# Mixing stage: scaling moved to ScalarE and block ends reordered; gate-spreading stage: one-hot rows built from digits, in groups of 8 tokens

**Profiler page.** The page is one execution under the profiler, slowest core; times in us unless marked ns, Lnnn a source line. Parts: engine busy times, 40 slices in busy tenths (PEclk is TensorE's granted clock), DMA queues, the critical chain, the costliest instruction groups (busy, mean ns, idle before and its releaser), DMA issues.

```text
span 3451.2 us, 53134 instructions
## 1 busy us (share of the span) xinstructions
PE 3081.7 (89%) x18363; PEld 2675.2 (78%) x18363; DVE 2788.3 (81%) x5480; ACT 822.0 (24%) x1131; POOL 1137.1 (33%) x1145
## 2 busy tenths in 40 slices
PE   7999999689979277569999999999999999999998
PEld 5776666568768155459998998999899899989997
DVE  3445555328899999769999998999999899999964
ACT  2222222112111033212222222222222222222232
POOL 0000000000000155435545554555555455555500
PEclk9999999799989699979999999999999999999999
DMA  6000002311100036599889988988999899899941
GB/s 212 19 18 18 18 19 88 113 49 49 41 33 13 1 97 194 154 332 322 318 307 326 321 318 305 325 318 304 326 323 320 302 322 320 303 331 322 324 146 62
DMA packets 283189, 693.07 MB, mean 201 GB/s; under 512 B 26696, under 2 KB 111948, under 8 KB 283088
## 3 DMA queue, kind: packets, MB, share of 16 engines
q0 software_dynamic: 112896, 411.09, 34.2%
q1 hardware_dynamic: 167888, 272.60, 22.3%
q10 hardware_dynamic: 2304, 8.39, 0.7%
HBM read 633.28 MB, written 58.72 MB: 201 GB/s over the span
## 4 chain that ended last, share of the span: by engine, by line
PE 43%; DVE 9%; issue 3%; ACT 1%; DMA 0%; DVEq 0%; ACTq 0%; SPq 0%; PEldq 0%
PE ob L1289 20%; PE pj L1270 20%; PE tr L1260 3%; DVE xg L1424 2%; DVE xo L1451 2%; DVE ring L1417 2%; DVE dt_lo L1429 1%; DVE up_lo L1439 1%; DMA fg<-in_final_g 0%; DVE pr L1435 0%; DVE s_lo L1444 0%; DVE xo L1544 0%; DVE done L1506 0%; ACT L1352 0%; ACT done L1378 0%
## 5 line engine op out<-in xcount | busy, mean ns | idle before, releaser
L1236 POOL DMA_INDIRECT ring<-in_peer_down,rows x384 | 477.4, 1243 | 536.5 <-DVE ring L1417 215.0
L1236 POOL DMA_INDIRECT ring<-in_peer_up,rows x384 | 473.9, 1234 | 351.0 <-DVE xg L1424 162.1
L1289 PE MATMUL ob<-up_hi,s_hi 128*128 128x512 f32 x1300 | 509.3, 392 | 19.8 <-DVE xo L1451 19.8
L1289 PE MATMUL ob<-up_lo,s_hi 128*128 128x512 f32 x1300 | 508.9, 391 | 0.0
L1289 PE MATMUL ob<-up_hi,s_lo 128*128 128x512 f32 x1300 | 508.4, 391 | 0.0
L1424 DVE SCALAR_TENSOR_TENSOR xg<-ring,weight,xg 128x1024 f32<-128x1024 f32 x384 | 493.4, 1285 | 10.8 <-DVE weight L1492 4.8
L1270 PE MATMUL pj<-xt_hi,dt_hi 128*128 128x320 f32 x2048 | 477.7, 314 | 3.5 <-ACT pr L1320 3.5
L1270 PE MATMUL pj<-xt_hi,dt_lo 128*128 128x320 f32 x2048 | 467.1, 309 | 0.0
L1270 PE MATMUL pj<-xt_lo,dt_hi 128*128 128x320 f32 x2048 | 466.9, 309 | 0.0
L1417 DVE SCALAR_TENSOR_TENSOR ring<-ring,xng 128x1024 f32<-128x1024 f32 x384 | 454.5, 1217 | 1.8 <-DMA ring<-in_peer_down,rows 1.7
L1451 DVE TENSOR_TENSOR xo<-ob,xo 128x1024 f32<-128x1024 f32 x325 | 394.5, 1217 | 37.0 <-PE ob L1289 36.8
(11 more groups left out here) (256 smaller groups left out, 4162.9 us busy)
## 6 DMA issues: line engine op xcount, KB each, us to landing
raw<-in_peer_down SPq DMA_DIRECT2D x129, 512.0 KB, 9.4
upr<-in_peer_up SPq DMA_DIRECT2D x128, 512.0 KB, 7.7
gate_scratch<-whole SPq DMA_DIRECT2D x5, 8192.0 KB, 30.3
gw<-gate_scratch SPq DMA_DIRECT2D x128, 320.0 KB, 6.2
weights<-in_w_in SPq DMA_DIRECT2D x7, 2048.0 KB, 15.2
weights<-in_peer_wq SPq DMA_DIRECT2D x4, 2048.0 KB, 7.9
ring<-in_peer_down,rows POOLq DMA_INDIRECT x384, 6.9
ring<-in_peer_up,rows POOLq DMA_INDIRECT x384, 6.9
```

The lines of the kernel that those rows point to most:

```text
L1236: nc.gpsimd.indirect_dma_start(buf[:, :], None, table, bass.IndirectOffsetOnAxis(ap=index, axis=0)).then_inc(arrived, 16)
L1289: last = mm(OB[(par + tb) % 2][:, d], a[turn][j][:, tok], u[turn][j][:, d], start=(n == 0), stop=(n == 5))
```

**Old kernel.**

| what | value |
|---|---|
| median of three runs | 3451.39 us |
| profiled execution, its own time | 3452.95 us |
| span in the trace | 3451.2 us |
| granted TensorE clock, mean | 0.951 |
| PE, PEld, DVE, ACT, POOL busy | 89%, 78%, 81%, 24%, 33% |
| gate-spreading matmuls, first to last | 1188.4 to 1448.0 us |

**Reference program.**

```python
def hybrid_layer(x, ...):
    h = rms_norm(x, norm1_g)
    proj = h @ w_in
    rq, rk, rv, rg, mx, mv, mo, mi, mf = jnp.split(proj, split_idx, axis=-1)
    rq = rotary(rq.reshape(b, s, RET_HEADS, RET_DK).astype(f32), pos)
    rk = rotary(rk.reshape(b, s, RET_HEADS, RET_DK).astype(f32), pos) * (RET_DK ** -0.5)
    ...
    o_ret = head_group_norm(retention(rq, rk, rv), ret_norm_g).reshape(b, s, D_RET)
    y_ret = jax.nn.silu(rg.astype(f32)) * o_ret
    c = jax.nn.silu(causal_dwconv(mx, m_conv_w, m_conv_b)).astype(f32)
    ...
    hm = head_group_norm(mlstm(mq, mk, mvv, i_pre, log_f), m_norm_g).reshape(b, s, D_MLSTM)
    y_m = jax.nn.sigmoid(mo.astype(f32)) * (hm + m_skip.astype(f32) * c)
    x = x + jnp.concatenate([y_ret, y_m], axis=-1).astype(x.dtype) @ w_out
    x = x + peer(rms_norm(x, norm2_g), peer_wq, peer_keys, peer_down, peer_up)
    return x

# retention: chunks of 64 with a decay matrix inside, and a carried state
#   scores = (q @ k^T) * intra_decay;  o = scores @ v + (q @ state) * q_decay
#   state  = chunk_decay * state + (k * k_decay)^T @ v
# peer: per token and head (8), the 16 best of 128 x 128 experts, found by two digits:
#   expert = i1 * 128 + i2, gates = softmax(best)
#   out = sum over experts of gates * gelu(xn . down[expert]) * up[expert]
```

**Patch.** In the mixing stage the scaling of xT into hT goes from VectorE (two 128x512 products) to ScalarE (eight 128x128 copies with a scale). On TensorE the gate projection moves behind the retention matmuls of the block before. On VectorE the decayed scores move ahead of the skip product, the weighted values and the output gate's reciprocal, and the state update ahead of the copy of the gates; the mx projection waits for ScalarE's exponential of mo and no longer for that reciprocal.

In the spreading stage a group is 8 tokens. The first row is an outer product of two short one-hot rows, coarse (8 wide, times the gate) and fine (16 wide), which are made for 64 tokens at a time. The first rows are made in two halves of 4 tokens, each behind its own semaphore. VectorE compares six second rows, ScalarE makes the other two as relu(1 - |key - i|), and GpSimd does nothing. There are four result buffers of two PSUM banks.

```diff
--- before.py
+++ after.py
@@ -279,8 +279,17 @@
                 act.wait_ge(e[after], n)
                 A.activation(out, src, ACT.Copy, **kw).then_inc(e[signal], 1)
 
+            def scaled(b):
+                act.wait_ge(e["xT_ready"], b + 1)
+                for k in range(KC):
+                    last = A.activation(hT[:, k, :], hv(TR0 if k < 4 else TR1)[:, k % 4, :], ACT.Copy,
+                                        scale=g1[:, k:k + 1])
+                last.then_inc(e["hT_done"], 1)
+
             def body(b, front=True, tail=True, more=True):
 
+                if front:
+                    scaled(b)
                 if tail:
                     copy(G[:, 0:H, :], hv(RT), "o_ready", b, "o_copied")
                     copy(mqT[:, :, :], hv(TR0), "mq_ready", b, "mqT_copied")
@@ -322,6 +331,7 @@
                     copy(kT[:, :, :], hv(TR1), "kT_ready", b + 1, "kT_copied")
 
...
@@ -349,15 +359,6 @@
 
             def body(b, front=True, tail=True, more=True):
                 step = Chain(dve, e["dve_step"])
-                if front:
-
-                    dve.wait_ge(e["xT_ready"], b + 1)
-                    for k2, bk in enumerate((TR0, TR1)):
-                        gain = g1[:, 4 * k2:4 * k2 + 4].unsqueeze(2).broadcast_to([P, 4, P])
-                        last = V.tensor_tensor(hT[:, 4 * k2:4 * k2 + 4, :], hv(bk), gain, ALU.mult)
-                    last.then_inc(e["hT_done"], 1)
-                    dve.wait_ge(e["gates_ready"], b + 1)
-                    V.tensor_copy(gsb[:, :], sm_gate).then_inc(e["gsb_done"], 1)
                 if tail:
 
                     dve.wait_ge(e["s_ready"], b)
@@ -365,6 +366,10 @@
                         last = V.scalar_tensor_tensor(S[:, h, :], S[:, h, :], gamma_p[h], hv(UP)[:, h, :],
                                                       ALU.mult, ALU.add)
                     last.then_inc(e["s_done"], 1)
+                if front:
+                    dve.wait_ge(e["gates_ready"], b + 1)
+                    V.tensor_copy(gsb[:, :], sm_gate).then_inc(e["gsb_done"], 1)
+                if tail:
                     memory(step, b, 0)
                 if front:
 
@@ -422,6 +427,11 @@
                     step(V.tensor_scalar(srg[:, :, :], srg[:, :, :], 1.0, None, ALU.add))
                     step(V.reciprocal(srg[:, :, :], srg[:, :, :]))
                     V.tensor_tensor(srg[:, :, :], hv(P1), srg[:, :, :], ALU.mult).then_inc(e["srg_done"], 1)
+
+                    dve.wait_ge(loaded["late"], 16 * LATE)
+                    dve.wait_ge(e["scores_ready"], b + 1)
+                    V.tensor_tensor(scd[:, :, :], hv(RT), decay_t[:, :, :], ALU.mult).then_inc(e["scd_done"], 1)
+
                     for h in range(H):
                         V.tensor_scalar(skc[:, h, :], cT[:, h, :], skip[:, h:h + 1], None, ALU.mult)
 
@@ -435,10 +445,6 @@
                     dve.wait_ge(e["mo_exp"], b + 1)
                     step(V.tensor_scalar(smo[:, :, :], smo[:, :, :], 1.0, None, ALU.add))
                     V.reciprocal(smo[:, :, :], smo[:, :, :]).then_inc(e["smo_done"], 1)
-
-                    dve.wait_ge(loaded["late"], 16 * LATE)
-                    dve.wait_ge(e["scores_ready"], b + 1)
-                    V.tensor_tensor(scd[:, :, :], hv(RT), decay_t[:, :, :], ALU.mult).then_inc(e["scd_done"], 1)
 
             def rotary(b, name, bk, t0):
 
@@ -573,11 +579,6 @@
                     for k in range(KC):
                         last = tp(hv(TR0 if k < 4 else TR1)[:, k % 4, :], xs[:, k * P:(k + 1) * P], ident[:, :])
                     last.then_inc(e["xT_ready"], 1)
-                    pe.wait_ge(e["hT_done"], b + 1)
-                    pe.wait_ge(loaded["g"], 16)
-                    for k in range(KC):
-                        last = mm(sm_gate, hT[:, k, :], w_in[:, k, MI:MI + 2 * H], start=(k == 0), stop=(k == KC - 1))
-                    last.then_inc(e["gates_ready"], 1)
                 if tail:
 
                     pe.wait_ge(e["scd_done"], b)
@@ -588,7 +589,13 @@
                     for h in range(H):
                         last = mm(hv(UP)[:, h, :], kr[:, h, :], v[:, h, :], start=True, stop=True)
                     last.then_inc(e["s_ready"], 1)
-
+                if front:
+                    pe.wait_ge(e["hT_done"], b + 1)
+                    pe.wait_ge(loaded["g"], 16)
+                    for k in range(KC):
+                        last = mm(sm_gate, hT[:, k, :], w_in[:, k, MI:MI + 2 * H], start=(k == 0), stop=(k == KC - 1))
+                    last.then_inc(e["gates_ready"], 1)
+                if tail:
                     pe.wait_ge(loaded["late"], 16 * LATE)
                     for h in range(H):
                         last = mm(hv(TR0)[:, h, :], mwq[:, h, :], cT[:, h, :], start=True, stop=True)
@@ -598,7 +605,7 @@
                     last.then_inc(e["mk_ready"], 1)
                 if front:
                     if tail:
-                        pe.wait_ge(e["smo_done"], b)
+                        pe.wait_ge(e["mo_exp"], b)
                     by_channel(b, P0, "mx", MX, None)
                     pe.wait_ge(e["gsb_done"], b + 1)
                 if tail:
@@ -1017,8 +1024,12 @@
 def pair_stage(nc, io, g_dram, pair_t, blocks):
 
 
-    GROUP, SLOTS = 4, 8
-    PER = SLOTS
+    GROUP, BY_ACT = 8, 2
+    BY_DVE = GROUP - BY_ACT
+    SPAN = 64
+    PER_SPAN, PER_BLOCK = SPAN // GROUP, P // GROUP
+    DEEP = 4
+    COARSE, FINE = 8, 16
     held = []
     with ExitStack() as ctx:
         ctx.callback(clear_semaphores, nc, held)
@@ -1030,27 +1041,33 @@
             held.append(nc.alloc_semaphore(name))
             return held[-1]
 
-        first = [sb(f"first{i}", [P, P]) for i in range(SLOTS)]
-        second = sb("second", [P, SLOTS, P])
-        key = sb("key", [P, 2])
+        first = [sb(f"first{i}", [P, GROUP, P]) for i in range(2)]
+        second = [sb(f"second{i}", [P, BY_DVE, P]) for i in range(2)]
+        other = [sb(f"other{i}", [P, BY_ACT, P]) for i in range(DEEP)]
+        away = [sb(f"away{i}", [P, BY_ACT, P]) for i in range(2)]
         iota = sb("iota2", [P, P])
+        whole_key = sb("whole_key", [P, SPAN], U32)
+        coarse_key = sb("coarse_key", [P, SPAN], U32)
+        digit = sb("digit2", [P, 2, SPAN])
+        coarse = sb("coarse", [P, SPAN, COARSE])
+        fine = sb("fine", [P, SPAN, FINE])
         whole = [sb(f"whole{i}", [P, P, P]) for i in range(2)]
-        banks = [ctx.enter_context(nc.psum_tensor(f"gb{i}", [P, 512], F32)) for i in range(2)]
+        banks = [ctx.enter_context(nc.psum_tensor(f"gb{i}", [P, GROUP, P], F32)) for i in range(DEEP)]
         iota_in, stored = sem("g_iota_in"), [sem(f"g_stored{i}") for i in range(2)]
         hot = [sem(f"g_hot{i}") for i in range(2)]
-        hot2 = [sem(f"g_hot2{i}") for i in range(2)]
-        key_set = sem("g_key_set")
-        used = [Count(sem(f"g_used{i}"), 1) for i in range(2)]
-        copied = [Count(sem(f"g_copied{i}"), 1) for i in range(2)]
+        hot2 = [sem(f"g_hot2{i}") for i in range(DEEP)]
+        dve_step, act_step = sem("g_dve_step"), sem("g_act_step")
+        halved = [Count(sem(f"g_halved{i}"), 1) for i in range(DEEP)]
+        summed = [Count(sem(f"g_summed{i}"), 1) for i in range(DEEP)]
+        copied = [Count(sem(f"g_copied{i}"), 1) for i in range(DEEP)]
         block = ctx.enter_context(nc.Block())
-        LOOPS = P // PER
 
         @block.sync
         def _(sp):
             sp.dma_start(iota[:, :], io["iota"]).then_inc(iota_in, 16)
             for b in range(blocks):
-                for i in range(2):
-                    copied[i].wait(sp, (b + 1) * LOOPS)
+                for i in range(DEEP):
+                    copied[i].wait(sp, (b + 1) * PER_BLOCK // DEEP)
                 sp.dma_start(g_dram[:, :, b * P:(b + 1) * P].rearrange("a c t -> c a t"),
                              whole[b % 2][:, :, :]).then_inc(stored[b % 2], 16)
             for i in range(2):
@@ -1058,62 +1075,104 @@
 
         @block.vector
         def _(dve):
+            V = nc.vector
+
+            def digits(step, n):
+
+                at = bass.ds(n * SPAN, SPAN)
+                step(V.tensor_copy(whole_key[:, :], pair_t[:, 0, at]))
+                step(V.tensor_scalar(coarse_key[:, :], whole_key[:, :], 4, None, ALU.logical_shift_right))
+                step(V.tensor_copy(digit[:, 0, :], coarse_key[:, :]))
+                step(V.scalar_tensor_tensor(digit[:, 1, :], digit[:, 0, :], -float(FINE), pair_t[:, 0, at], ALU.mult,
+                                            ALU.add))
+                for hot_digit, i, width in ((coarse, 0, COARSE), (fine, 1, FINE)):
+                    last = V.tensor_tensor(hot_digit[:, :, :],
+                                           iota[:, 0:width].unsqueeze(1).broadcast_to([P, SPAN, width]),
+                                           digit[:, i, :].unsqueeze(2).broadcast_to([P, SPAN, width]), ALU.is_equal)
+                step(last)
```

(116 more changed lines are left out.)

**Outcome.** Change in run time: -3.4%.

The changed kernel takes 3334.52 us (3333.25 to 3336.92, 4 runs) against 3452.53 us before (median of 4 runs); the ratio is 0.9661, with a 95% interval of 0.9644 to 0.9677. That is 118 us less. The profiled execution has a span of 3335.3 us and a mean granted clock of 0.955.

What follows compares the result with a forecast made beforehand. Both changed stages were taken as bound by VectorE where the change acts; 3451 us less 65 (mixing) and 55 (spreading) is about 3332, said as 3336 allowing for new waits, 8 in 10 between 3310 and 3372.

Steps and rivals of the forecast that it cites:

- the larger term: Mixing stage, block boundaries: ending TensorE's idle and most of the half-speed stretch gains 7 x 9.5, about 65 us.
- the smaller one: Gate-spreading stage: 20.3 us for 64 tokens against 26, about 205 us in all for 260, a gain of 55.
- fits under VectorE with its digits: Spreading stage: TensorE's loads, 1.96 us, and ScalarE's 2.2 us for 8 tokens are covered by VectorE's work.
- strongest way to the other side: Spreading stage: digits idle TensorE 3 to 4 us, clock 0.50; stage 310 us, kernel 3471 us; slower given 0.02.

**Why the prediction was right in the total, and where its parts were off.**

It forecast 3336 us and the kernel takes 3334.5. Its two terms were off by 9 us each, in opposite directions, so the closeness is partly luck. The mechanism of the larger term was right; the smaller one had a step wrong. The main cause of the gain is that TensorE no longer stands still, and no longer runs at half speed behind the standstill, at the block boundaries of the mixing stage: 74 of the 118 us.

**Mixing stage: forecast 65 us, measured 74.** The prediction said that VectorE's program order holds up hT, that moving the scaling to ScalarE and the decayed scores forward ends that wait, and that the half clock behind it mostly goes. All held: idle time of TensorE at a boundary 7.7 to 0.9 us, granted clock behind it 0.50 to 1.00, eight copies of ScalarE in 2.17 us (forecast 2.5). The size was off for two reasons. The prediction took 9.5 us for each of seven boundaries (66.5, said as 65): they gave 69, 5.8 at the first, where TensorE had waited only 2.5 us, and 9.9 to 11.3 at the others. And it counted nothing for the last block, where the decayed scores had also stood behind other VectorE work and TensorE's wait for them fell from 4.51 to 0.85 us; what follows the last boundary became 5.8 us shorter. The move to ScalarE is needed: with the scaling put back on VectorE and the reordering kept the kernel took 3392.9 us, and the mixing stage kept only 18 of its 74 us. What the move would give without the reordering was not run. Of the 74, at least 19 are the clock: the old kernel, with 30 useless matmuls put into TensorE's wait at each boundary and nothing else changed, went from 3450.0 to 3431.4 us and its mixing stage ended 20 us sooner, with half speed left at three of seven boundaries. The Trainium skill, in "TensorE: Matmul & The Clock Gate", Part 1, says that a gate lowers the array's clock to 1.2 GHz by how busy TensorE has lately been; the trace agrees, with 0.50 granted behind 7.7 us of rest and 1.00 behind 0.9 us.

**Spreading stage: forecast 55 us (205 left of 260), measured 46 in its copies (211.5 for 257.8) and 44 in the whole stage (216 for 260).** VectorE's prices were right: 2.08 us for 8 tokens where 2.1 was said, and 3.74 us for the digits of 64, for which 3.5 was said as an estimate. Ten times one digits part and eight groups is 203 to 204 us. What failed is the step that TensorE, too, "fits under VectorE with its digits". It left TensorE's clock at full, although the prediction named the danger as its strongest way to the other side. The digits leave TensorE idle for 3.96 us, the clock then is 0.57 for 3.2 us, and VectorE waits for TensorE, 12.8 us in all. With 14 useless matmuls in each of those pauses the clock was 1.00, the waits were gone, the copies took 197.4 us and the kernel 3317.9. The danger was priced as if it lasted, at 310 us for the stage; it lasts for one to two groups of eight.

**What the sum took as fixed.** It held the last store at its old length; it landed in 25.6 us for 30.3, which gave over 4, and no run tells why. The way from the router to the first spreading matmul became 3 us longer, as the first digits stand there, and router and expert stage became some 2 us longer each.

**What the prediction did not see.** It took 1.62 us for 4 tokens as VectorE's own cost. Of that, 0.125 us was one operation held up by GpSimd: with the new mixing stage alone, the untouched old spreading stage ran at 1.495 us for 4 tokens in the run that was traced, its copies took 237.7 us, and the kernel took 3356.3 us, 94 less than before and not 74. In the trace before, 156 of the 160 groups have such an operation, in that one two. So 20 of the spreading stage's gain are this hold-up, which vanished since GpSimd has no work there any more. With the old stage all on VectorE, no row took over 361 ns against 456 to 470 before, and the time stayed (3449.0 us, where the old kernel's slow runs had 3449.8). Next to the quick rhythm the new spreading stage is worth only 22 us (3356.3 to 3334.5); next to the slow one 42 (the spreading change alone: 3407.4 us, for 3449.8 on the same chip).

The parts in short: 74 us mixing, at least 19 of that clock; 44 us for all the rest, the spreading stage with its last store, about 20 of that the hold-up. Why the same spreading code falls into one rhythm or the other stays open: behind the old mixing stage it was the slow one in the trace and by the times of most runs, behind the new one the quick one by the times of three runs in four. Only the place of GpSimd's comparison within VectorE's group was seen to differ.

**What to carry to other kernels.**

Where TensorE waits at a stage boundary, look at the granted clock in the stretch behind it before pricing the wait: here ending 7.7 us of idle time gave 10.4. When work is batched to save VectorE time (the digits), ask whether the batch makes a pause for TensorE: here a few useless matmuls in each pause gave 17 us more; the same work in smaller portions was not tried. And before taking an operation's measured pitch as its own cost, look at the minimum and maximum of its durations: a maximum a third above the median, once in nearly every round of the loop, was here another engine's doing, and it went with a change in another stage.

**What the runs showed of the hardware that was not expected.**

A 128x128 float32 tensor_scalar of VectorE that started some 40 ns behind a 128x128 tensor_scalar of GpSimd took 456 to 470 ns in 156 groups; in the group shown it took 460 where its neighbours took 333 to 374, and the next one started 0.38 us behind it instead of 0.26. GpSimd's own operation mostly took 716 to 721 ns, and VectorE did not wait for its end. With VectorE's operation 7 ns ahead of GpSimd's, in the quick rhythm, it took 347 ns. The Trainium skill, in "SBUF — State Buffer", "Who interferes with whom", says that VectorE in a two-port mode and GpSimd exclude each other for a whole instruction; here the hold-up was 0.12 us, so the trace bears out that the two engines disturb each other and not that length; in which mode VectorE's operation ran, no run here shows.

A lower clock could appear with little idle time just ahead of it: with the filled boundary, after 1.0 us of waiting and 2.4 us of full speed, the clock was 0.52 for 3.5 us, as at two more boundaries, while at three others with the same work and the same wait it stayed at 1.00; in the changed kernel, a wait of 0.9 us, here ahead of the retention matmuls, was followed by 1.00 throughout.
